# Hybrid attention layer on eight cores: order of the first adaLN weight loads, one engine for the first h_hi tile, and the last root on ScalarE

**Profile.** How to read it: one execution, slowest core, us unless ns; L and a number is a source line. 1 busy time by engine, 2 the same in 40 slices (tenths; PEclk the granted TensorE clock), 3 DMA queues, 4 the chain that set the end, 5 groups by cost and what they waited for, 6 DMA issues and landing times.

```text
span 169.8 us, 3188 instructions; the slowest of 8 cores (167.9 to 169.8 us)
## 1 busy us (share of the span) xinstructions
PE 160.6 (95%) x1239; PEld 116.1 (68%) x1239; DVE 90.9 (54%) x189; ACT 65.1 (38%) x129; POOL 49.9 (29%) x44
## 2 busy tenths in 40 slices
PE   6986899999999999999999999999999999999990
PEld 6963566666866785378899887777787866556650
DVE  0232685775366459976940044995884376106322
ACT  3140413333223138725140252469836243135120
POOL 3003160444340503899943050333343000000001
PEclk9999999999999999999999999999999999999999
DMA  5899999999999999899968295044952979995001
GB/s 85 219 274 310 340 306 309 327 326 317 285 309 324 319 313 301 215 267 305 367 186 253 59 300 151 0 125 127 308 168 90 269 248 340 302 340 231 4 0 64
DMA packets 15135, 39.83 MB, mean 235 GB/s; under 512 B 3088, under 2 KB 3600, under 8 KB 15120
## 3 DMA queue, kind: packets, MB, share of 16 engines
q1 hardware_dynamic: 14832, 39.51, 75.2%
q10 hardware_dynamic: 288, 0.11, 0.4%
HBM read 39.35 MB, written 0.26 MB: 233 GB/s over the span
## 4 chain that ended last, share of the span: by engine, by line
PE 63%; issue 22%; DMA 7%; SPq 2%; ACT 1%; DVE 1%; POOL 1%; POOLq 0%; ACTq 0%
PE bank L889 14%; PE bank L891 12%; PE bank L890 12%; DMA raw<-in_ada 7%; PE bank L913 5%; PE bank L1032 4%; PE bank L1081 2%; PE bank L996 2%; SPq L293 2%; PE bank L992 2%; PE bank L1216 2%; PE bank L1001 2%; PE bank L1190 2%; PE bank L1235 1%; PE bank L932 1%
## 5 line engine op out<-in xcount | busy, mean ns | idle before, releaser
L343 POOL TENSOR_TENSOR w_lo<-raw,w_hi 128x768 fp32r<-128x768 f32 (+2 forms) x24 | 37.5, 1570 | 51.3 <-ACT w_hi L388 46.6
L388 ACT ACTIVATE w_hi<-raw 128x768 fp32r<-128x768 f32 (+2 forms) x24 | 16.8, 701 | 18.0 <-DMA raw<-in_w 13.2
L889 PE MATMUL bank<-w_hi,h_hi 128*128 128x264 f32 (+1 forms) x64 | 23.0, 359 | 0.0
L889 PE MATMUL bank<-h_hi,w_hi 128*128 128x512 f32 x52 | 21.7, 416 | 0.0
L890 PE MATMUL bank<-w_lo,h_hi 128*128 128x264 f32 (+1 forms) x64 | 21.6, 337 | 0.0
L891 PE MATMUL bank<-w_hi,h_lo 128*128 128x264 f32 (+1 forms) x64 | 21.5, 337 | 0.0
L891 PE MATMUL bank<-h_hi,w_lo 128*128 128x512 f32 x52 | 20.4, 393 | 0.0
L890 PE MATMUL bank<-h_lo,w_hi 128*128 128x512 f32 x52 | 20.4, 392 | 0.0
L1032 PE MATMUL bank<-raw,h_own 128*64 128x512 f32 x64 | 16.0, 607 | 0.0
L498 ACT ACTIVATE pT<-bank 128x512 f32<-128x512 f32 x12 | 7.1, 595 | 18.1 <-PE bank L1216 18.1
L889 PEld LDWEIGHTS bank<-w_hi,h_hi 128*128 128x128 f32 x64 | 12.0, 188 | 2.6 <-POOL w_lo L343 0.8
(11 more groups left out here) (205 smaller groups left out, 258.6 us busy)
## 6 DMA issues: line engine op xcount, KB each, us to landing
raw<-in_ada SPq DMA_DIRECT2D x16, 512.0 KB, 14.1
raw<-in_wq SPq DMA_DIRECT2D x8, 512.0 KB, 12.9
raw<-in_gate SPq DMA_DIRECT2D x8, 512.0 KB, 3.9
raw<-in_wz SPq DMA_DIRECT2D x8, 512.0 KB, 7.8
raw<-in_wo SPq DMA_DIRECT2D x8, 512.0 KB, 10.3
raw<-in_w SPq DMA_DIRECT2D x8, 384.0 KB, 13.3
raw<-in_w2nd SPq DMA_DIRECT2D x8, 260.0 KB, 9.1
raw<-in_fv SPq DMA_DIRECT2D x8, 256.0 KB, 4.5
```

The source lines that it names most:

```text
L343: pool.tensor_tensor(w_lo[:, s, 0:w], raw[:, UNIT[u] % NRAW, 0:w], w_hi[:, s, 0:w].bitcast(F32), ALU.subtract).then_inc(split_done, 1)
L388: act.activation(w_hi[:, n % NSPLIT, 0:w], raw[:, UNIT[u] % NRAW, 0:w], ACT.Copy).then_inc(hi_done, 1)
L889: pe.matmul(dst, l_hi, r_hi, start=start, stop=False)
```

**Starting point.**

| | before |
|---|---|
| median of 3 runs | 171.55 us (171.21 to 171.92) |
| the profiled execution, its own time | 171.75 us |
| its span, slowest core | 169.8 us |
| spans of the 8 cores | 167.9 to 169.8 us |
| TensorE busy | 160.6 us (95% of the span) |
| VectorE, ScalarE, GpSimd busy | 90.9, 65.1, 49.9 us |
| DMA | 39.83 MB, mean 235 GB/s |
| chain that ended last | PE 63%, issue 22%, DMA 7%, SPq 2% |

**Task.**

```python
def rms_norm(x, g):
    xf = x.astype(jnp.float32)
    y = xf * lax.rsqrt(jnp.mean(xf * xf, axis=-1, keepdims=True) + RMS_EPS)
    return y.astype(x.dtype) * g

def hybrid_layer(x, c, g_pre, g_post, w_ada, b_ada, w_in, ...):
    shift, scale, gate = jnp.split(jax.nn.silu(c) @ w_ada + b_ada, 3, axis=-1)
    h = rms_norm(x, g_pre) * (1.0 + scale[:, None, :]) + shift[:, None, :]
    proj = h @ w_in
    ...   # forgetting attention heads and native sparse attention heads, gated
    y = jnp.concatenate([y_fox, y_nsa], axis=-1) @ w_out
    return x + gate[:, None, :] * rms_norm(y, g_post)
```

**Patch.** Three things. The load of the third adaLN tile (the second chunk's first) is issued only after the second tile (the first chunk's last) has landed; all loads behind it on the queue follow. The whole first tile of h_hi is written by VectorE, where before each of ScalarE and VectorE wrote half. The inverse root of the last normalisation is a square root by ScalarE (its argument read from PSUM, scaled and biased in the same instruction) and a reciprocal by VectorE, where before VectorE scaled and GpSimd raised to the power -0.5; a square root of a constant is run earlier on ScalarE.

```diff
--- before.py
+++ after.py
@@ -158,9 +158,11 @@
         negm = sb("negm", [P, 2])
         rowsum = sb("rowsum", [P, NI])
         rinv = sb("rinv", [P, NI])
-        ssq = sb("ssq", [P, 3])
+        ssq = sb("ssq", [P, 2])
         rstd_o = sb("rstd_o", [P, 1])
         mhalf = sb("mhalf", [P, NT + 1])
+        eps = sb("eps", [P, 1])
+        root_o = sb("root_o", [P, 2])
         rows = sb("rows", [P, 2, 512])
         xres = sb("xres", [P, 512])
         yT = sb("yT", [P, NPAIR, P])
@@ -242,8 +244,8 @@
         gate_acc, g_ready, gg_done = sem("gate_acc"), sem("g_ready"), sem("gg_done")
         z_used, z_tanh, sz_done, zT_ready, yn_done = (sem(n) for n in ("z_used", "z_tanh", "sz_done", "zT_ready", "yn_done"))
         y_done, yT_ready, yT_done, o_ready = (sem(n) for n in ("y_done", "yT_ready", "yT_done", "o_ready"))
-        osq_done, osum_ready, ovar_done, orstd_done, omul_done, o_done, stored = (sem(n) for n in (
-            "osq_done", "osum_ready", "ovar_done", "orstd_done", "omul_done", "o_done", "stored"))
+        osq_done, osum_ready, oroot_done, orstd_done, omul_done, o_done, stored = (sem(n) for n in (
+            "osq_done", "osum_ready", "oroot_done", "orstd_done", "omul_done", "o_done", "stored"))
         dve_own = sem("dve_own")
 
         ident = kon[:, K_ID:K_ID + P]
@@ -294,6 +296,8 @@
             for n, u in enumerate(UNITS):
                 if n >= NRAW:
                     sp.wait_ge(*released[UNITS[n - NRAW]])
+                elif u == ("ada", 2):
+                    sp.wait_ge(raw_landed[UNIT["ada", 1]], 16)
                 kind, i = u
                 w = WIDTH[kind]
                 sp.dma_start(raw[:, n % NRAW, 0:w], d[kind][i]).then_inc(raw_landed[n % NRAW], 16)
@@ -330,6 +334,7 @@
             pool.memset(vcz[:, :, :], 0.0).then_inc(fills_done, 1)
             pool.memset(hid[:, :, :], 0.0).then_inc(fills_done, 1)
             pool.memset(hsum[:, :], 0.0).then_inc(fills_done, 1)
+            pool.memset(eps[:, :], EPS).then_inc(fills_done, 1)
             pool.wait_ge(fills_done, 2)
             for m in (0, 2):
                 pool.wait_ge(var_done, m + 2)
@@ -348,7 +353,7 @@
                 pool.wait_ge(swapped, 4 * i + 4)
                 pool.tensor_tensor(t_swap[:, i, :], t_swap[:, i, :], cs[:, 1, :], ALU.mult).then_inc(sin_done, 1)
 
-            pool.wait_ge(h_hi_done, 2)
+            pool.wait_ge(h_hi_done, 1)
             for n in range(7):
                 low(n)
             pool.wait_ge(var_done, NT + 1)
@@ -364,8 +369,6 @@
             block_inputs(pool, 0, bk_done)
             for n in range(KD + 4, len(SPLIT)):
                 low(n)
-            pool.wait_ge(ovar_done, 1)
-            pool.tensor_tensor(rstd_o[:, :], ssq[:, 2:3], mhalf[:, 0:1], ALU.pow).then_inc(orstd_done, 1)
 
 
         @block.scalar
@@ -392,9 +395,9 @@
                 act.wait_ge(xn_done, c + 1)
                 act.wait_ge(mod_done, 2 * c + 2)
 
-                n = SEQ // 2 if c == 0 else SEQ
-                act.activation(h_hi[:, c, 0:n], xT[:, c, 0:n], ACT.Identity, bias=shift[:, c:c + 1], scale=amul[:, c:c + 1])\
-                   .then_inc(h_hi_done, 1)
+                if c:
+                    act.activation(h_hi[:, c, :], xT[:, c, :], ACT.Identity, bias=shift[:, c:c + 1], scale=amul[:, c:c + 1])\
+                       .then_inc(h_hi_done, 1)
                 if c == 0:
                     act.activation(rstd[:, :], RSTD_BANK[:, :], ACT.Copy).then_inc(rstd_done, 1)
                 if c == 5:
@@ -446,7 +449,7 @@
                 act.activation(hid[:, :, 0:NCMP], bank[7][:, 0:2 * NCMP].rearrange("p (g n) -> p g n", g=2),
                                ACT.Tanh, scale=0.5).then_inc(hid_tanh, 1)
 
-            act.wait_ge(fills_done, 6)
+            act.wait_ge(fills_done, 7)
             act.wait_ge(q_used, KD)
             for h in range(2):
                 r = slice(HD * h, HD * h + HD)
@@ -535,12 +538,15 @@
                 if s == N_NSA + 2:
                     yT_copy(0)
                     yT_copy(1)
+            act.activation(root_o[:, 1:2], eps[:, :], ACT.Sqrt)
             for n in range(2, NPAIR):
                 yT_copy(n)
             for half in range(2):
                 act.wait_ge(o_ready, half + 1)
                 act.activation(o_sb[:, 256 * half:256 * half + 256], OUT_BANK[half][:, 0:256], ACT.Square,
                                accum_out=ssq[:, half:half + 1]).then_inc(osq_done, 1)
+            act.wait_ge(osum_ready, 1)
+            act.activation(root_o[:, 0:1], bank[5][:, 0:1], ACT.Sqrt, bias=eps[:, 0:1], scale=1.0 / DM).then_inc(oroot_done, 1)
 
 
         @block.vector
@@ -598,12 +604,10 @@
                 dve.wait_ge(mod_done, 2 * c + 2)
                 dve.wait_ge(xn_done, c + 1)
                 if c == 0:
-                    n = SEQ // 2
-                    dve.tensor_scalar(h_hi[:, 0, n:SEQ], xT[:, 0, n:SEQ], amul[:, 0:1], shift[:, 0:1], ALU.mult, ALU.add)\
-                       .then_inc(h_hi_done, 1)
+                    dve.tensor_scalar(h_hi[:, 0, :], xT[:, 0, :], amul[:, 0:1], shift[:, 0:1], ALU.mult, ALU.add).then_inc(h_hi_done, 1)
                 dve.tensor_scalar(h32[:, :], xT[:, c, :], amul[:, c:c + 1], shift[:, c:c + 1], ALU.mult, ALU.add).then_inc(h32_done, 1)
                 dve.wait_ge(h32_done, c + 1)
-                dve.wait_ge(h_hi_done, c + 2)
+                dve.wait_ge(h_hi_done, c + 1)
                 dve.tensor_tensor(h_lo[:, c, :], h32[:, :], h_hi[:, c, :].bitcast(F32), ALU.subtract).then_inc(h_cut, 1)
 
 
@@ -873,8 +877,8 @@
                 c = slice(256 * half, 256 * half + 256)
                 dve.wait_ge(osq_done, half + 1)
                 dve.tensor_tensor(o_sb[:, c], OUT_BANK[half][:, 0:256], gg[:, c], ALU.mult).then_inc(omul_done, 1)
-            dve.wait_ge(osum_ready, 1)
-            dve.tensor_scalar(ssq[:, 2:3], bank[5][:, 0:1], 1.0 / DM, EPS, ALU.mult, ALU.add).then_inc(ovar_done, 1)
+            dve.wait_ge(oroot_done, 1)
+            dve.reciprocal(rstd_o[:, :], root_o[:, 0:1]).then_inc(orstd_done, 1)
             dve.wait_ge(orstd_done, 1)
             dve.wait_ge(omul_done, 2)
             dve.wait_ge(xres_in, 16)
@@ -985,7 +989,7 @@
 
             for c in range(2):
                 pe.wait_ge(hi_done, c + 1)
-                pe.wait_ge(h_hi_done, c + 2)
+                pe.wait_ge(h_hi_done, c + 1)
                 for i in range(6):
                     if c == 0 and i == 5:
                         pe.wait_ge(rstd_done, 1)
```

**Predicted.** TensorE was taken to wait for the first chunk until 20.86 us, then be nearly always busy. From 171.55 us, 0.3 for earlier loads and 0.3 for the last root gave 170.9 us, range 169.8 to 172.4.

**Effect.** The kernel now needs 1.7% more time.

The changed kernel takes 174.52 us (median of 4 runs, 174.12 to 174.88) against 171.38 us of the kernel before, timed beside it. The ratio is 1.0171, 95% interval 1.0147 to 1.0195: slower by 1.7%; the medians lie 3.1 us apart. The profiled core's span is 172.9 us, against 169.8.

The account below looks back on a forecast made before the run.

Parts of the forecast that it names:

- gap against earlier landing: At the fifth chunk's second adaLN half, earlier first landings and the queue gap roughly cancel; 0.3 us gain likeliest, of 1.1.
- first loads that land 1 to 1.5 us earlier: First chunk's loads: holding back the second chunk's leaves them more memory bandwidth, so they land 1 to 1.5 us earlier.
- 0.3 us of gain as likeliest: TensorE's gain from the fifth chunk's adaLN load on (wait at 36.27 us): 0.3 us, out of 1.1.
- 172.7 us as the worst: Slow case: first loads no earlier, fifth chunk's weights 1.5 us late, TensorE stalls; 172.7 us with the tail's gain.
- the gap's term: On the load queue: nothing new is issued until the landing, costing 0.3 to 1.5 us of lost transfer.
- just-in-time loads only in the fifth chunk: The fifth chunk's second adaLN half comes just in time: TensorE's weight load waits 0.38 us at 36.27 us.
- The gain at the front: First projection product, at 20.86 us before: can start at most about 1.1 us earlier, as GpSimd's roots end at 16.27.
- VectorE's whole h_hi: First h_hi tile: VectorE's whole takes about as long as ScalarE's half, 0.6 us; nothing gained or lost.
- The last root: Between VectorE's scaling and the last product, 0.83 us: ScalarE's root and reciprocal take about 0.5, gaining 0.3 us.
- its table load: The early square root brings ScalarE's table while ScalarE is idle.

**Why the prediction was wrong.**

**The main cause.** The wait lets the DMA queue run empty. With the wait taken out of the changed kernel it takes 170.6 us against 171.3 of before, and with the wait alone put into the kernel before it takes 173.6. The same wait put one chunk later, with 1.4 MB more on the queue, costs nothing (171.1 against 171.3 us), nor does a hold of the same loads that ends at 11 to 14 us (171.0). So it is neither the holding back nor the landing waited for, but the empty queue between 15 and 18 us and the low rate behind it: the slowest core moved 3.92 MB in 12 to 28 us where it had moved 5.20, by my estimate 3.9 us of transfer at the 325 GB/s of before. With the wait on the first chunk's first tile instead, which lands about 1.4 us earlier, the kernel took 173.5 us against 171.5; from the first projection product to the own tokens' queries the cores that ran dry took 45.5 to 47.2 us and the others 44.9 to 45.7.

**The failed step: gap against earlier landing.** The prediction had named the mechanism (nothing is issued until the landing, and later adaLN weights come just in time) but put the lost transfer at 0.3 to 1.5 us and let it cancel against first loads that land 1 to 1.5 us earlier. It worked neither size out from a row. It took "0.3 us of gain as likeliest" and 172.7 us as the worst; 174.5 was measured. As means over the eight cores, the first chunk's second tile landed at 16.10 us against 16.23, 0.1 us earlier, and the fourth and fifth chunk's second tiles landed 3.1 and 2.5 us later than before. There was nothing to cancel against, and the gap's term was about twice its upper bound. Three things made it large.

- The queue ran dry before the landing. On the slowest core the rate fell from 14.8 us on, and the wait ended only at 16.06, although a 384 KB projection tile was queued behind the awaited one. The Trainium skill, "DMA: Bandwidth & Descriptors", section "Why a DMA increments its semaphore by 16 and not by 1", says that up to 16 engines finish on their own and only the full count means that the data has landed. The fall 1.3 us ahead of the landing fits this, though the traces read here do not show single engines.
- The restart took time. After the issue at 16.06 us the rate was back only at about 17.6 us. The Trainium skill, same page, section "Anatomy of one DMA", puts the fixed cost of a transfer at about 2 us, on another issuing path and mostly at its end; the 1.5 us here lie at its start.
- The rate stayed low after the restart. On the slowest core it was 239 and 245 GB/s at 20 to 24 and 24 to 28 us, against 345 and 305 before and 334 and 330 without the wait. Of the 1.28 MB that were missing, 0.66 MB were lost there (the differences to the kernel before, times 4 us each). What ties this low rate to the gap is open: it came after a dry stretch in every run that had one, but within a run also on cores that did not run dry.

**Where it hits.** The prediction saw just-in-time loads only in the fifth chunk, at 36 us. The delay was larger, and TensorE already stood still for the second chunk (0.73 us at 22.25), then for the fourth (1.25 us at 33.53) and the fifth (0.55 us at 37.80), and at 76 us 1.23 us for a weight tile of the next group. From the first projection product to the queries of the own tokens the eight cores took 45.9 to 48.2 us, where they had taken 44.3 to 44.9. The stretch from there to the last product grew on the slowest core alone, by 2.0 us.

**The gain at the front.** The prediction expected the first product up to 1.1 us earlier from the bandwidth left to the first chunk. Core 0, the profiled core of the changed kernel, was 1.56 us earlier (19.32 against 20.88 us), which looks like that gain and is mostly not it. Over the eight cores the first product starts at 19.94 us on average before, 19.50 after, and 19.33 in the changed kernel without the wait; with the wait alone it is 19.02. Each is from one profiled run, and a core moves by more than 1 us between kernels that load alike up to here. No gain of the size that was expected is shown; 0.3 us is not excluded.

**What held.** VectorE's whole h_hi took 0.55 us against 0.60 for ScalarE's half, as predicted neither gain nor loss of note. The last root gained 0.33 us in the trace (0.3 predicted); its table load (1.28 us, on ScalarE at 160.25 us, in idle time) cost nothing. The Trainium skill, "ScalarE: Activation LUTs", section "Table sets: the hidden batching unit", says that tables come in sets and a switch of set needs a load; the one load seen there agrees. In whole-kernel times this gain can't be told from none: the kernel with both other edits and no wait has a ratio of 0.998, 0.9946 to 1.0014.

**What to carry to other kernels.**

In this kernel a wait for a landing on the queue that issues the loads was paid with an empty queue, unless enough work stood behind the transfer waited for: 0.4 MB cost 3.1 us, 0.9 MB still cost 2.0 us by the medians (in an interval of 0.6 to 2.3%), and with 1.8 MB no loss was seen. Where the loads run close to what the consumer takes, the queue's silence comes back at the next load that has no slack, so count that slack chunk by chunk before holding a load back. Compare all cores before putting an earlier start down to the change.

**What the runs showed of the hardware.**

The slow restart was not expected. After a dry stretch the engines were shown as busy (0.99 to 1.01 of their time at 20 to 28 us on the slowest core), yet moved 239 to 245 GB/s and not 305 to 345; at 24 to 28 us it was 240 to 260 GB/s on six cores and 282 and 289 on the other two, against 302 to 332 before. Holds that left more work on the queue showed 310 to 336 GB/s there (hold until the last piece of x) and 308 to 335 (wait one chunk later).

The low rate does not follow a core's own dry stretch. With the wait on the first tile, the four cores that did not run dry moved 289 to 311 GB/s at 24 to 28 us, much like the four that did (289 to 320). In the changed kernel the two cores with the mildest dip (182 and 199 GB/s at 16 to 18 us) kept 325 and 332 GB/s at 20 to 24 us and then fell to 244 and 240, as low as any. This speaks for something that the cores share rather than for each queue's own restart; no run here tests it.

A stall can also cost TensorE its clock. On core 4 of the changed kernel TensorE worked 0.35 of 2 us at 22 to 24 us, waiting 1.73 us for weights until 24.09 us. The granted clock then was 0.70 at 24 to 26 us and 0.50, which is 1.2 GHz, at 26 to 28. Four projection products in that stretch took 1.97 us, against 1.20 at full clock on core 0 of the kernel with the wait alone. This was seen on that core only, and it is part of that core's 48.2 us from the first projection product to the own tokens' queries, the longest of the eight.
